# The gated short convolution moved from GpSimd to VectorE in the output stage of a gated recurrence

## What was changed

GpSimd has no part left in the stage. VectorE forms `u` as before, and the middle tap as four scalings with the weight as a value per partition (`begin`); the outer taps are eight fused multiply-adds straight from `u`, without the tile `product` (`taps`); the product with bg comes last (`end`). `begin` stands between VectorE's shift of the decays and its wait for ScalarE's exponentials, `taps` and `end` between the products with q and the wait for the root.

```diff
--- before.py
+++ after.py
@@ -921,15 +921,11 @@
 def hgrn_outputs(k, s0, q, gate, key, bc, att, from_state, out, conv):
 
 
-    with ExitStack() as es, stage(k, "outputs", "shifted grown fed mixed squares sums logged root order conv") as (block, s):
+    with ExitStack() as es, stage(k, "outputs", "shifted grown fed mixed squares sums logged root order") as (block, s):
         conv.place(es)
         grow = sbuf(k, es, "grow", [P, 2, HG_HEADS, SEQ])
         sq = sbuf(k, es, "sq", [P, HG_HEADS * SEQ])
         rstd = sbuf(k, es, "rstd", [P, HG_HEADS * SEQ])
-
-        @block.gpsimd
-        def _(pool):
-            conv.run(pool, s, from_state)
 
         @block.vector
         def _(dve):
@@ -938,10 +934,14 @@
                 for h in range(HG_HEADS):
                     last = dve.tensor_scalar(grow[:, 1, h, :], bc[:, 1, h, :], k.back_total[:, h:h + 1], None, ALU.add)
                 last.then_inc(s.shifted, 1)
+            conv.begin(dve, order)
+            if from_state:
                 dve.wait_ge(s.grown, 2)
                 for d in range(2):
                     last = dve.tensor_tensor(grow[:, d, :, :], grow[:, d, :, :], q, ALU.mult)
                 last.then_inc(s.fed, 1)
+            conv.taps(dve, order)
+            conv.end(dve)
             dve.wait_ge(s.root, 1)
             for n in range(2):
                 half = slice(512 * n, 512 * (n + 1))
@@ -1033,39 +1033,37 @@
 class ShortConv:
 
 
-
-
     def __init__(self, k, l, grid, cg, bg, hv, out):
         self.k, self.l, self.grid, self.cg, self.bg, self.hv, self.out = k, l, grid, cg, bg, hv, out
+        self.w = k.small("conv_w").rearrange("p (l tap c) -> p l tap c", l=DEPTH, tap=3)
 
     def place(self, es):
         self.u = sbuf(self.k, es, "u", [P, 4, SEQ])
         self.y = sbuf(self.k, es, "y", [P, 4, SEQ])
-        self.product = sbuf(self.k, es, "product", [P, 4, SEQ])
-
-    def run(self, pool, s, from_state):
-        u, y, product = self.u, self.y, self.product
-        order = Order(pool, s.conv)
-        order(pool.tensor_tensor(u[:, :, :], self.cg, self.hv, ALU.mult))
-        w = self.k.small("conv_w").rearrange("p (l tap c) -> p l tap c", l=DEPTH, tap=3)
-        weights = lambda tap: w[:, self.l, tap, :].unsqueeze(2).broadcast_to([P, 4, SEQ])
-        order(pool.tensor_tensor(y[:, :, :], u[:, :, :], weights(1), ALU.mult))
+
+    def begin(self, dve, order):
+        order(dve.tensor_tensor(self.u[:, :, :], self.cg, self.hv, ALU.mult))
+        for c in range(4):
+            last = dve.tensor_scalar(self.y[:, c, :], self.u[:, c, :], self.w[:, self.l, 1, c:c + 1], None, ALU.mult)
+        order(last)
+
+    def taps(self, dve, order):
         for tap in (0, 2):
-            order(pool.tensor_tensor(product[:, :, :], u[:, :, :], weights(tap), ALU.mult))
-            for c in (slice(0, 2), slice(2, 4)):
-
-                step = GRID_W if self.grid and c.start == 2 else 1
-                rows = SEQ // GRID_W if self.grid and c.start == 0 else 1
-                pp = product[:, c, :].rearrange("p c (r w) -> p c r w", r=rows)
-                yy = y[:, c, :].rearrange("p c (r w) -> p c r w", r=rows)
+            for c in range(4):
+
+                step = GRID_W if self.grid and c >= 2 else 1
+                rows = SEQ // GRID_W if self.grid and c < 2 else 1
+                uu = self.u[:, c, :].rearrange("p (r w) -> p r w", r=rows)
+                yy = self.y[:, c, :].rearrange("p (r w) -> p r w", r=rows)
                 width = SEQ // rows
                 near, far = slice(0, width - step), slice(step, width)
                 src, dst = (near, far) if tap == 0 else (far, near)
-                last = pool.tensor_tensor(yy[:, :, :, dst], yy[:, :, :, dst], pp[:, :, :, src], ALU.add)
+                last = dve.scalar_tensor_tensor(out=yy[:, :, dst], in0=uu[:, :, src], scalar=self.w[:, self.l, tap, c:c + 1],
+                                                in1=yy[:, :, dst], op0=ALU.mult, op1=ALU.add)
             order(last)
-        if from_state:
-            pool.wait_ge(s.grown, 2)
-        pool.tensor_tensor(self.out, y[:, :, :], self.bg, ALU.mult)
+
+    def end(self, dve):
+        dve.tensor_tensor(self.out, self.y[:, :, :], self.bg, ALU.mult)
 
 
 def residual_project(k, name, x, gate, seqs):
```

## The program it belongs to

```python
def conv3(u, w, axis):
    n = u.shape[axis]
    pad = [(0, 0)] * u.ndim
    pad[axis] = (1, 1)
    up = jnp.pad(u, pad)
    return (w[0] * lax.slice_in_dim(up, 0, n, axis=axis)
            + w[1] * lax.slice_in_dim(up, 1, n + 1, axis=axis)
            + w[2] * lax.slice_in_dim(up, 2, n + 2, axis=axis))
...
def token_mixer(h, w_in_l, w_out_l, conv_w_l, lbf, lbb, s0f, s0b, conv_fn):
    iv, zf, zb, q, g, cg, bg, hv = jnp.split(h @ w_in_l, SPLITS, axis=-1)
    o_rec, s_f, s_b = hgrn2_mix(q, iv, zf, zb, g, lbf, lbb, s0f, s0b)
    o_conv = bg * conv_fn(cg * hv, conv_w_l)
    y = jnp.concatenate([o_rec, o_conv], axis=-1) @ w_out_l
    return y, s_f, s_b
```

## Baseline

| what | value |
|---|---|
| median of 3 runs | 4783.97 us (4783.88 to 4794.37) |
| profiled execution, own time | 4761.84 us |
| its span in the trace | 4760.0 us |
| granted TensorE clock, mean | 0.96 of full speed |
| busy: TensorE, VectorE, ScalarE, GpSimd | 3996.3, 2996.5, 1931.2, 1042.0 us |
| outputs, context, layer 1: from 425.2 us on; VectorE waits for the root | 9.58 us |
| outputs, tokens, layer 1: from 498.7 us on; VectorE waits for the root | 15.04 us |
| outputs, tokens, layer 2: from 2215.5 us on; VectorE waits for the root | 14.95 us |

### One profiled run, no edit

How to read it: one execution, slowest core, us unless ns; L and a number is a source line. 1 busy time by engine, 2 the same in 40 slices (tenths; PEclk the granted TensorE clock), 3 DMA queues, 4 the chain that set the end, 5 groups by cost and what they waited for, 6 DMA issues and landing times. The chain is left out here.

```text
span 4760.0 us, 57738 instructions
## 1 busy us (share of the span) xinstructions
PE 3996.3 (84%) x20807; PEld 2891.0 (61%) x20807; DVE 2996.5 (63%) x6030; ACT 1931.2 (41%) x4199; POOL 1042.0 (22%) x950
## 2 busy tenths in 40 slices
PE   7895787777777777796877777799989998999999
PEld 3684663233233232395732222689989997998899
DVE  7548556676666676567666665556566573564565
ACT  7632223333333333452433333454434353444553
POOL 0006214344444444204144444000010003000000
PEclk9997899999999999997999999999999998999999
DMA  9420139999999999640699999315524540254244
GB/s 376 164 86 1 54 138 421 421 420 416 417 412 418 417 414 415 276 138 23 235 421 421 421 416 414 119 62 172 159 99 144 160 160 7 72 167 150 84 151 151
DMA packets 205741, 1143.69 MB, mean 240 GB/s; under 512 B 24064, under 2 KB 25600, under 8 KB 106640
## 3 DMA queue, kind: packets, MB, share of 16 engines
q0 software_dynamic: 110592, 805.36, 40.9%
q1 hardware_dynamic: 94864, 334.65, 20.7%
HBM read 1138.87 MB, written 1.05 MB: 239 GB/s over the span
## 5 line engine op out<-in xcount | busy, mean ns | idle before, releaser
L1347 PE MATMUL bank<-rows,diag 128*128 128x512 f32 x2304 | 1087.3, 617 | 369.6 <-ACT diag L1406 369.6
L415 PE MATMUL bank<-x_high,w_high 128*128 128x272 f32 (+3 forms) x3560 | 1102.4, 310 | 22.9 <-DVE x_low L500 20.2
L415 PE MATMUL bank<-x_high,w_low 128*128 128x272 f32 (+3 forms) x3560 | 1084.1, 305 | 0.0
L415 PE MATMUL bank<-x_low,w_high 128*128 128x272 f32 (+3 forms) x3560 | 1081.7, 304 | 0.0
L1347 PEld LDWEIGHTS bank<-rows,diag 128*128 128x128 f32 x2304 | 424.8, 194 | 1025.3 <-ACT diag L1406 587.1
L1453 DVE CUSTOM_DVE_ANT_0 junk<-rows,hT 128x1024 f32<-128x1024 f32 x576 | 705.6, 1225 | 408.7 <-DMA rows<-in_peer_uv,expert 404.4
L442 ACT CAST w_high<-ring 128x1024 fp32r<-128x1024 f32 (+2 forms) x541 | 555.1, 1029 | 882.4 <-PE bank L415 869.1
L1303 POOL DMA_INDIRECT rows<-in_peer_uv,expert x576 | 615.8, 1069 | 1111.6 <-PE bank L1347 807.2
L485 DVE TENSOR_TENSOR w_low<-ring,w_high 128x1024 fp32r<-128x1024 f32 (+2 forms) x541 | 647.5, 1199 | 324.2 <-ACT w_high L442 322.7
L415 PEld LDWEIGHTS bank<-x_high,w_high 128*128 128x128 f32 (+1 forms) x3560 | 673.3, 189 | 65.3 <-DVE x_low L500 24.8
L415 PEld LDWEIGHTS bank<-x_low,w_high 128*128 128x128 f32 (+1 forms) x3560 | 674.4, 189 | 22.6
(11 more groups left out here) (396 smaller groups left out, 4812.8 us busy)
## 6 DMA issues: line engine op xcount, KB each, us to landing
ring<-in_w_gate_up SPq DMA_DIRECT2D x176, 512.0 KB, 3.5
ring<-in_w_mod SPq DMA_DIRECT2D x96, 512.0 KB, 5.4
ring<-in_w_in SPq DMA_DIRECT2D x64, 512.0 KB, 3.5
ring<-in_fox_w_in SPq DMA_DIRECT2D x64, 512.0 KB, 3.5
ring<-in_w_down SPq DMA_DIRECT2D x64, 512.0 KB, 3.4
ring<-in_peer_wq SPq DMA_DIRECT2D x32, 512.0 KB, 3.5
ring<-in_gdn_w_in SPq DMA_DIRECT2D x32, 512.0 KB, 4.0
ring<-in_w_down SPq DMA_DIRECT2D x32, 384.0 KB, 3.6
```

Source lines behind the costliest of these rows:

```text
L415: last = pe.matmul(k.bank[c % outs_banks][0:m, 0:nt], w[:, slot, cols], xx[:, t, t0:t0 + nt], start=(t == 0 and n_pass == 0), stop=(t == K ...
L1347: last = pe.matmul(k.bank[2 * (i % 2) + half][:, :], diag[:, n % 4, :], slot(n)[:, D + half * 512:D + (half + 1) * 512], start=(e == 0), s ...
```

## Measured

Run time went down by 0.59%.

| what | before | after |
|---|---|---|
| median of 20 runs | 4783.44 us | 4746.02 us |
| lowest to highest | 4760.22 to 4794.37 us | 4737.17 to 4794.46 us |
| ratio to before, 95% interval | | 0.9941 [0.9926, 0.9957] |
| profiled execution, own time | 4761.84 us | 4745.75 us |

The kernel became 0.59% faster: by the ratio 28 us of 4783, with an interval of 21 to 35. The medians themselves are 37 us apart, the means 30 (4778.8 and 4748.8 us). The two profiled executions are only 16 us apart: that of after reaches the first of the three stages 5.2 us later (430.39 instead of 425.23), ahead of all that the change touches. Executions of one and the same kernel differ by 20 us and more; the experiments' traces show where.

What follows compares the result with a forecast made beforehand. In three short stages only waits that end last count: GpSimd's end in the first, VectorE's slow additions in the others. 4.4 + 7.2 + 4.2 + 2 = 17.8 us off 4784 gave 4766 us, range 4757 to 4775.

Steps and rivals of the forecast that it cites:

- The main cause: Second and third stage: GpSimd and VectorE in each other's way; VectorE's four additions take 7.80 us, alone 1.4 us.
- The first stage: First stage: GpSimd's last product ends 4.4 us after VectorE's; without it the stage ends with VectorE's norm, saving 4.4 us.
- The start of TensorE's products: Other two stages: TensorE starts 6.5 to 7.6 us earlier in one, 3.7 to 4.5 in the other; summed as 7.2 and 4.2.
- The term of the clock: TensorE's first four matmuls after the gap, 2.08 and 2.07 us against 1.03 later: about 1 us back in each stage.
- The way to slower: Scalings of 1.7 to 1.9 us belong to VectorE itself, outlasting the wait: about 4804 us; slower had chance 0.04.

## Looking back

### Why the prediction was right on the mechanism and too small in the size

The forecast was 4766 us (4757 to 4775), from a sum of 17.8 us; the median came out at 4746, below the range, by the ratio 28 us less than before (21 to 35).

**The main cause was named rightly.** GpSimd's convolution held up VectorE's additions, and with them ScalarE's exponentials, the products with q and TensorE. Each addition of 128x256 took 0.35 us alone and up to 2.5 us beside GpSimd. Holding GpSimd's convolution back until the products with q were done, and moving nothing to VectorE, brought the four additions of the second stage from 7.8 to 1.14 us and shortened the two stages by 10.1 and 6.9 us. The kind of wait shows in the third stage of the trace of before: the addition begun 0.18 us ahead of GpSimd takes 0.35 us, and the three begun beside it end 0.15 us behind GpSimd's instructions. The Trainium skill says it on the page "SBUF — State Buffer", section "SBUF: two separate sides": VectorE, in an operation that uses two ports or has two inputs in SBUF, and GpSimd contend for a shared pair of ports, which goes to whoever starts first "for the whole instruction". The trace agrees: these additions last 2.05 to 2.45 us beside GpSimd instructions of 1.89 to 2.39.

**The first stage was right.** Forecast: GpSimd ends last, 4.4 us behind VectorE. Measured: 4.72 us less; most of the surplus is VectorE's last product, 1.22 us instead of the 1.50 beside GpSimd. VectorE's convolution took 7.1 us against a forecast of 8.4 and stayed within the wait for the root. In the other two stages VectorE still waits 10.50 and 8.87 us for the root, with the taps done, so they are free there.

**The start of TensorE's products was nearly right.** Forecast 7.2 and 4.2 us earlier in the second and third stage, measured 6.1 and 4.7. In the second stage the matmuls that fill TensorE's time until then took 8.12 us instead of 6.49, and they set the start: the granted clock over their first 3.2 us was 0.59 instead of 1.00. This is not tied to the stage: with the stage time put back into the changed kernel the second stage's took 6.49 us and the third's 8.12.

**The term of the clock was mis-sized.** The prediction compared the first four products of each stage (2.08 us against 1.03) and gave 1 us for each stage. But three groups of four ran slow, not one, as the timeline of before shows for the second stage (the first group starts at 512.84, and from the fourth on they start 0.86 us apart):

```profile
514.70 1.91 PE L980 MATMUL bank<-grow,states 128*128 128x256 f32 x4
...
516.41 1.51 PE L980 MATMUL bank<-att,values 128*128 128x256 f32 x4
...
517.76 1.03 PE L980 MATMUL bank<-grow,states 128*128 128x256 f32 x4
```

The 32 products took 9.4 and 9.3 us before and 7.07 after, 2.3 and 2.2 us less. With the gap alone filled by more matmuls, and the additions as slow as ever, they took 7.17 at a granted clock of 1.00. With this and the measured starts, the stages give 4.7 + 8.5 + 6.9 = 20.1 us, and 4764 us would still have been in the range.

**The step that put the range wrong was to take the stages' gain for that of the median.** Executions of the same kernel differ by how long TensorE's clock stays low in one stretch. In an execution of before of 4785.34 us the three stages were nearly as long as in one of 4761.84 (78.1 and 77.5 us), but one attention over 16 heads, 900 us later, took 74.6 us at a mean granted clock of 0.57 instead of 56.1 at 0.82. The median of before, 4784, lies by its time with the execution that has such a loss; the profiled execution, at 4762, has none. The prediction subtracted 17.8 us from the median as if that loss were sure to stay. In after it became rare: the profiled execution, at 4745.75 us about as long as the median, is without it, though another trace of after has it (74.6 us at 0.57). Of 20 executions each, 12 of before and 2 of after took 20 us or more above the shortest of their kernel. Ten of 20 executions fewer with a loss of 18.5 us are 9 us on average, an estimate from these counts and the attention's two lengths; with the stages' 20.1 us that makes 29, and the means are 30 us apart.

With the stage time put back into the changed kernel, as repeated products on VectorE, the median was 4764.98 us, 0.21% below before (0.03 to 0.39%), about 10 us, although its stages sum to 77.55 us. That is the part of the gain that the stage lengths don't explain. By what way the change makes the loss rarer is not settled: giving the time back by itself did not bring the loss back. With the convolution left on GpSimd and only held back, 2 of 12 executions were such long ones (16 of 29 of before beside it), so GpSimd's absence is not needed for it; with TensorE's gap filled and the additions still waiting there were 5 of 12. The Trainium skill's page "TensorE: Matmul & The Clock Gate", section "What's actually happening", says that the gate's clockwork does not restart with the kernel, so that the same kernel has more or fewer slow matmuls from run to run. The traces agree that it varies (the same attention took 55.8 to 57.5 us, 64.6 or 74.6 us), and no run here shows that this is the reason.

**The way to slower fell with its condition.** The forecast's way to about 4804 us needed scalings that are slow of themselves. The additions and scalings of 128x256 took some 0.35 us each, in the changed kernel and, for the additions, with GpSimd held back.

### What to carry to other kernels

When an instruction of VectorE takes several times what the same form takes elsewhere, lay its end against the ends of GpSimd's instructions; if they coincide, starting GpSimd's work later can be worth as much as moving it (here 17.0 us in two stages, against 15.4 by the move). Count a clock penalty over all matmuls until the pace is back, not over the first group. And before a gain is subtracted from a median, compare the median with the profiled execution: here they were 22 us apart, as a stretch elsewhere runs in more than one way, and the range has to allow for its share to change.

### What was not expected of the hardware

- The wait seems to go both ways. GpSimd's product with a tap's weights, a 128x1024 instruction, takes 1.89 us in five of six cases. It takes 2.75 us in the one where it starts (at 2225.47) while a product of VectorE's with q is under way (2224.45 to 2226.47). Where GpSimd starts first (507.78), it takes 1.89 us and VectorE's product with q behind it (507.97) 2.78 instead of 1.2. This is one case; with GpSimd held back until those products were done, all six took 1.89 us.
- The same 344 or so matmuls of an attention over 16 heads took 55.8 to 57.5 us at a granted clock of 0.80 to 0.83, and 74.6 us at 0.57, in both kernels. It was the first of the two attentions in one trace and the second in another, never both, and in a third trace the first took 64.6 us at 0.68. In all three traces of before the first attention begins at a granted clock of 0.50, behind a stretch in which TensorE was busy for about half of the time (2.6 of 5 us). The 0.50 lasted some 20, 40 and 65 us, with TensorE busy throughout, and then 1.00 came back within the same attention.
